# A two-layer streaming encoder on eight cores: inputs laid out by the host, constants on another queue

**Trace summary.** How to read it: one execution, slowest core, us unless ns; L and a number is a source line. 1 busy time by engine, 2 the same in 40 slices (tenths; PEclk the granted TensorE clock), 3 DMA queues, 4 the chain that set the end, 5 groups by cost and what they waited for, 6 DMA issues and landing times.

```text
span 1262.1 us, 21989 instructions; the slowest of 8 cores (1250.3 to 1262.1 us)
## 1 busy us (share of the span) xinstructions
PE 1085.9 (86%) x5888; PEld 445.6 (35%) x5888; DVE 937.9 (74%) x1208; ACT 883.6 (70%) x1215; POOL 189.1 (15%) x229
## 2 busy tenths in 40 slices
PE   3379898898796988988989989989989887898998
PEld 1124343343343333343343343343343342233443
DVE  2086767632354799999999999999999999995332
ACT  2043241235664899999999989989989989886332
POOL 4003545434430000000000000000000001001335
PEclk9689999998899999999999999999999998898999
DMA  9996667650001000000000000000000001900223
GB/s 160 195 209 142 148 152 158 139 129 9 9 1 35 9 10 14 13 10 18 10 10 18 10 9 18 18 1 18 17 10 10 1 2 16 144 1 9 84 76 125
DMA packets 83990, 68.36 MB, mean 54 GB/s; under 512 B 39200, under 2 KB 66848, under 8 KB 83872
## 3 DMA queue, kind: packets, MB, share of 16 engines
q1 hardware_dynamic: 67504, 50.70, 15.6%
q0 software_dynamic: 16368, 16.25, 9.2%
HBM read 66.41 MB, written 16.78 MB: 66 GB/s over the span
## 4 chain that ended last, share of the span: by engine, by line
PE 46%; ACT 17%; issue 15%; DVE 15%; DMA 4%; POOL 1%; DVEq 1%; ACTq 1%; SPq 1%; POOLq 0%
PE ps L503 8%; ACT E L798 7%; PE ps L529 5%; PE ps L457 5%; PE ps L577 5%; PE ps L592 4%; PE ps L563 4%; PE ps L617 4%; ACT spb L805 3%; PE ps L483 3%; DVE ab L1037 3%; PE ps L581 3%; ACT lnv L783 3%; DVE sAB L923 3%; DMA Win<-a_w_in 2%
## 5 line engine op out<-in xcount | busy, mean ns | idle before, releaser
L798 ACT ACTIVATE E<-ps 128x1024 f32<-128x1024 f32 (+1 forms) x320 | 306.5, 958 | 15.3 <-PE ps L581 11.8
L1031 DVE SCALAR_TENSOR_TENSOR ab<-E,gb 128x1024 bf16<-128x1024 f32 (+1 forms) x160 | 178.2, 1114 | 22.1 <-ACT gb L813 18.2
L1021 DVE SCALAR_TENSOR_TENSOR E<-E,U 128x1024 f32<-128x1024 f32 (+1 forms) x160 | 178.5, 1116 | 17.4 <-ACT E L798 3.8
L1037 DVE TENSOR_TENSOR ab<-E,gb 128x1024 bf16<-128x1024 f32 (+1 forms) x160 | 177.3, 1108 | 0.0
L805 ACT ACTIVATE spb<-E 128x1024 bf16<-128x1024 f32 (+1 forms) x160 | 159.4, 996 | 11.6 <-DVE E L1021 10.4
L813 ACT ACTIVATE gb<-ps 128x1024 f32<-128x1024 f32 (+1 forms) x160 | 152.6, 954 | 20.9 <-DVE ab L1037 14.4
L577 PE MATMUL ps<-QT,KT 64*128 64x512 bf16 (+1 forms) x640 | 120.1, 366 | 47.1 <-ACT E L798 39.1
L457 PE MATMUL ps<-xh,Win 128*128 128x512 bf16 x512 | 122.3, 397 | 11.9 <-DMA Win<-a_w_in 8.8
L617 PE MATMUL ps<-ab,Vt 128*64 128x512 bf16 (+1 forms) x704 | 125.4, 368 | 2.7 <-DVE ab L1031 2.2
L592 PE MATMUL ps<-spb,cstb 128*128 128x256 bf16 (+1 forms) x384 | 89.4, 328 | 33.2 <-ACT spb L805 30.5
L323 POOL DMA_DIRECT2D xh<-b_w_out x1 | 0.9, 939 | 702.1 <-PE ps L617 702.1
(11 more groups left out here) (94 smaller groups left out, 1572.2 us busy)
## 6 DMA issues: line engine op xcount, KB each, us to landing
xT_sb<-xT SPq DMA_DIRECT2D x32, 256.0 KB, 11.0
wst<-w_kv SPq DMA_DIRECT2D x64, 128.0 KB, 3.5
wst<-b_w_in SPq DMA_DIRECT2D x64, 128.0 KB, 3.3
outT<-xT_sb SPq DMA_DIRECT2D x32, 256.0 KB, 2.3
Win<-a_w_in POOLq DMA_DIRECT2D x8, 512.0 KB, 28.1
Wout<-a_w_out POOLq DMA_DIRECT2D x1, 2048.0 KB, 71.6
Wgate<-ple_gate_w POOLq DMA_DIRECT2D x1, 2048.0 KB, 88.1
wscr_k<-wsb SPq DMA_DIRECT2D x32, 64.0 KB, 2.7
```

Of the source, the lines that this page charges most:

```text
L798: e.activation(out=dst[:, :, lo:TT], in_=ps[:, 0:2, lo:TT], func=AF.Exp).then_inc(a_e, 1)
L1021: e.scalar_tensor_tensor(E1[n % 2][:, :, lo:TT], E1[n % 2][:, :, lo:TT], 1.0, U0[:, :, lo:TT], ALU.add, ALU.mult).then_inc(v_p, 1)
L1031: e.scalar_tensor_tensor(ab[1][:, :, lo:TT], E1[n % 2][:, :, lo:TT], -1.0, gb[:, :, lo:TT], ALU.add, ALU.mult).then_inc(v_as, 1)
L1037: e.tensor_tensor(ab[0][:, :, lo:TT], E0[n % 3][:, :, lo:TT], gb[:, :, lo:TT], ALU.mult).then_inc(v_ae, 1)
```

**Starting point.**

- median of three executions: 1266.02 us
- profiled execution: its own time, span of its slowest core: 1263.18 us, 1262.1 us
- TensorE busy: 1085.9 us, 86% of the span
- VectorE busy: 937.9 us, 74%
- ScalarE busy: 883.6 us, 70%
- GpSimd busy: 189.1 us, 15%
- GpSimd's DMA queue: packets, MB, share of 16 DMA engines: 16368, 16.25, 9.2%
- the hardware DMA queues: packets, MB, share: 67504, 50.70, 15.6%

**Reference program.**

```python
# per batch element: x (2048, 1024), p (2, 2048, 256)
# layer 0
h = rms_norm(x, a_norm); u, z = split(h @ a_w_in, 2)
pooled = trailing_means(u, windows 2, 4, 8, 16 by 256-channel group) - u
mixed = per_group(pooled @ a_w_group) * a_scale
x = x + (mixed * silu(z)) @ a_w_out
x = x + (p[0] @ ple_w[0]) * sigmoid(x @ ple_gate_w[0])
# layer 1
k, v = split(rms_norm(x, kv_norm) @ w_kv, 2); k = rms_norm(k per head)
q, z = split(rms_norm(x, b_norm) @ b_w_in, 2); q = rms_norm(q per head)
o = stick_breaking_attention(q, k, v)          # 16 heads of 64
x = x + (o * silu(z)) @ b_w_out
x = x + (p[1] @ ple_w[1]) * sigmoid(x @ ple_gate_w[1])
```

**Change tried.** The host stores x, the embeddings p and the layer-0, output, embedding and gate weights in the order in which SBUF holds them, so that one load reads one run per partition. Quarter `g` of `Win` becomes one load (16 KB of f32 per partition) instead of two loads of 1 KB pieces; x tile 0 becomes four loads of 4 KB per partition instead of eight of 2 KB, and each later x tile one load of 16 KB per partition instead of eight loads. The layer-1 weights `w_kv` and `b_w_in` are untouched. The three loads of constants go from SyncE's queue to ScalarE's. GpSimd issues its weight loads first, and clears only the 16 halo columns of `ubuf` instead of all 528.

```diff
-    xT_d = din("xT", [D, S])
-    pT_d = din("pT", [2, PLE, S])
+    xT_d = din("xT", [NTT, 128, NC_, TT])
+    pT_d = din("pT", [2, NTT, 128, 2, TT])
...
-    awin_d = din("a_w_in", [D, 2 * D])
-    awg_d = din("a_w_group", [D, 256])
-    awout_d = din("a_w_out", [D, D])
+    awin_d = din("a_w_in", [4, 128, NC_, 2, 256])
+    awg_d = din("a_w_group", [128, 8, 256])
+    awout_d = din("a_w_out", [128, NC_, D])
...
-    xT = sb("xT_sb", [128, NC_, S], F32, at)
+    xT = sb("xT_sb", [128, NTT, NC_, TT], F32, at)
...
-    Win = sb("Win", [128, NC_, 2 * D], BF16, a0)
+    Win = sb("Win", [128, 4, NC_, 2, 256], BF16, a0)
...
     def sp_program():
         e = nc.sync
-        e.dma_start(out=vecs[:], in_=vecs_d).then_inc(d_vecs, 16)
-        e.dma_start(out=cstb[:], in_=cst_d).then_inc(d_cst, 16)
-        e.dma_start(out=rcf[:], in_=rc_d).then_inc(d_rc, 16)
-        for tt in range(NTT):
-            if tt > 0:
-
-                e.wait_ge(d_win[tt], 32)
-            for c in range(NC_):
-                e.dma_start(out=xap(c, tt), in_=xT_d[c * 128:(c + 1) * 128, tt * TT:(tt + 1) * TT]
-                            ).then_inc(d_x0[c] if tt == 0 else d_x[tt], 16)
+        for i in range(NC_ // 2):
+            e.dma_start(out=xT[:, 0, 2 * i:2 * i + 2, :], in_=xT_d[0, :, 2 * i:2 * i + 2, :]).then_inc(d_x0[i], 16)
+        for tt in range(1, NTT):
+
+            e.wait_ge(d_win[tt], 16)
+            e.dma_start(out=xT[:, tt, :, :], in_=xT_d[tt]).then_inc(d_x[tt], 16)
...
     def pool_program():
         e = nc.gpsimd
-        e.memset(ubuf[:], 0.0).then_inc(g_init, 1)
+        for g in range(4):
+            e.dma_start(out=Win[:, g, :, :, :], in_=awin_d[g]).then_inc(d_win[g], 16)
+            if g == 0:
+                e.dma_start(out=Wg[:], in_=awg_d).then_inc(d_wg, 16)
+
+                e.memset(ubuf[:, :, 0:HALO], 0.0).then_inc(g_init, 1)
+        e.dma_start(out=Wout0[:], in_=awout_d).then_inc(d_wout0, 16)
+        e.dma_start(out=Wple0[:], in_=plew_d[0]).then_inc(d_wple0, 16)
+        e.dma_start(out=Wgate0[:], in_=gate_d[0]).then_inc(d_wgate0, 16)
         e.wait_ge(d_vecs, 16)
         e.tensor_scalar(qgain[:, 0:1], vecs[:, V_QN:V_QN + 1], SB_SCALE, 1.0, ALU.mult, ALU.mult).then_inc(g_init, 1)
-        awin_v = awin_d.rearrange("(kc p) n -> p kc n", p=128)
-        for g in range(4):
-            for h in range(2):
-                c0 = h * D + g * 256
-                e.dma_start(out=Win[:, :, c0:c0 + 256], in_=awin_v[:, :, c0:c0 + 256]).then_inc(d_win[g], 16)
-            if g == 0:
-                e.dma_start(out=Wg[:], in_=awg_d.rearrange("(kc p) n -> p kc n", p=128)).then_inc(d_wg, 16)
...
     def pool_pload(e, layer, tt):
-        for kc in range(2):
-            e.dma_start(out=PL[layer]['pb'][tt % 2][kc], in_=pT_d[layer, kc * 128:(kc + 1) * 128, tt * TT:(tt + 1) * TT]
-                        ).then_inc(d_p[layer][tt % 2], 16)
+        e.dma_start(out=PL[layer]['pb'][tt % 2], in_=pT_d[layer, tt]).then_inc(d_p[layer][tt % 2], 16)
...
     def act_program():
         e = nc.scalar
+        e.dma_start(out=cstb[:], in_=cst_d).then_inc(d_cst, 16)
+        e.dma_start(out=vecs[:], in_=vecs_d).then_inc(d_vecs, 16)
+        e.dma_start(out=rcf[:], in_=rc_d).then_inc(d_rc, 16)
...
```

More of the change, by code:

```diff
@@ L116, in build_program @@
     rc_d = din("rc", [128, 64])
-    awin_d = din("a_w_in", [D, 2 * D])
-    awg_d = din("a_w_group", [D, 256])
-    awout_d = din("a_w_out", [D, D])
+    awin_d = din("a_w_in", [4, 128, NC_, 2, 256])
+    awg_d = din("a_w_group", [128, 8, 256])
+    awout_d = din("a_w_out", [128, NC_, D])
     wkv_d = din("w_kv", [D, 2 * D])
     bwin_d = din("b_w_in", [D, 2 * D])
-    bwout_d = din("b_w_out", [D, D])
-    plew_d = din("ple_w", [2, PLE, D])
-    gate_d = din("ple_gate_w", [2, D, D])
+    bwout_d = din("b_w_out", [128, NC_, D])
+    plew_d = din("ple_w", [2, 128, 2, D])
+    gate_d = din("ple_gate_w", [2, 128, NC_, D])
     out_d = nc.dram_tensor("outT", [D, S], F32, kind="ExternalOutput").ap()
@@ L197, in xap @@
     def xap(c, tt):
-        return xT[:, c, tt * TT:(tt + 1) * TT]
+        return xT[:, tt, c, :]
     rstd = [lnv[0][:], lnv[1][:], lnv[0][:], lnv[1][:], lnv[0][:], lnv[1][:], U0[:, 0, :], U0[:, 1, :]]
@@ L204, in build_program @@
                x1b=[[xh[:, c, :] for c in range(NC_)], [xh_b[:, c, :] for c in range(NC_)]],
-               pb=[[pooled[b][:, k, :] for k in range(2)] for b in range(2)],
+               pb=[pooled[0][:], pooled[1][:]],
                sg=[ubuf[:, i, 0:TT] for i in (0, 1)], tm=[ubuf[:, i, 0:TT] for i in (2, 3)]),
@@ L209, in build_program @@
                     [kq0[c // 4][:, (c % 4) * TT:(c % 4 + 1) * TT] for c in range(NC_)]],
-               pb=[[pc[:, k, :] for k in range(2)], [ab[0][:, k, :] for k in range(2)]],
+               pb=[pc[:], ab[0][:]],
                sg=[lnv[0][:], lnv[1][:]], tm=[U0[:, 0, :], U0[:, 1, :]])]
     d_vecs, d_cst, d_rc = sem("d_vecs"), sem("d_cst"), sem("d_rc")
-    d_x0 = [sem(f"d_x0_{c}") for c in range(NC_)]
+    d_x0 = [sem(f"d_x0_{c}") for c in range(NC_ // 2)]
     d_x = [None] + [sem(f"d_x{tt}") for tt in range(1, NTT)]
@@ L294, in pool_program @@
         e = nc.gpsimd
-        e.memset(ubuf[:], 0.0).then_inc(g_init, 1)
+        for g in range(4):
[6 more added lines that the diff above has]
+        e.dma_start(out=Wgate0[:], in_=gate_d[0]).then_inc(d_wgate0, 16)
         e.wait_ge(d_vecs, 16)
         e.tensor_scalar(qgain[:, 0:1], vecs[:, V_QN:V_QN + 1], SB_SCALE, 1.0, ALU.mult, ALU.mult).then_inc(g_init, 1)
-        awin_v = awin_d.rearrange("(kc p) n -> p kc n", p=128)
-        for g in range(4):
-            for h in range(2):
-                c0 = h * D + g * 256
-                e.dma_start(out=Win[:, :, c0:c0 + 256], in_=awin_v[:, :, c0:c0 + 256]).then_inc(d_win[g], 16)
-            if g == 0:
-                e.dma_start(out=Wg[:], in_=awg_d.rearrange("(kc p) n -> p kc n", p=128)).then_inc(d_wg, 16)
-        e.dma_start(out=Wout0[:], in_=awout_d.rearrange("(kc p) n -> p kc n", p=128)).then_inc(d_wout0, 16)
-        e.dma_start(out=Wple0[:], in_=plew_d[0].rearrange("(kc p) n -> p kc n", p=128)).then_inc(d_wple0, 16)
-        e.dma_start(out=Wgate0[:], in_=gate_d[0].rearrange("(kc p) n -> p kc n", p=128)).then_inc(d_wgate0, 16)
         for r in range(len(ROUNDS)):
@@ L322, in pool_program @@
         e.wait_ge(p_ave, (NC_ - 1) * NS)
-        e.dma_start(out=Wout1, in_=bwout_d.rearrange("(kc p) n -> p kc n", p=128)).then_inc(d_wout1, 16)
-        e.dma_start(out=Wgate1, in_=gate_d[1].rearrange("(kc p) n -> p kc n", p=128)).then_inc(d_wgate1, 16)
-        e.dma_start(out=Wple1, in_=plew_d[1].rearrange("(kc p) n -> p kc n", p=128)).then_inc(d_wple1, 16)
+        e.dma_start(out=Wout1, in_=bwout_d).then_inc(d_wout1, 16)
+        e.dma_start(out=Wgate1, in_=gate_d[1]).then_inc(d_wgate1, 16)
+        e.dma_start(out=Wple1, in_=plew_d[1]).then_inc(d_wple1, 16)
         pool_pload(e, 1, 0)
@@ L446, in pe_front @@
         if tt == 0:
-            e.wait_ge(d_win[g], 32)
+            e.wait_ge(d_win[g], 16)
         for cl in range(2):
@@ L456, in pe_front @@
                         e.wait_ge(v_xh, NC_ * tt + kc + 1)
-                    ins = e.matmul(ps[:, k % 4, :], Win[:, kc, z * D + c * 128:z * D + (c + 1) * 128], xh[:, kc, :],
+                    ins = e.matmul(ps[:, k % 4, :], Win[:, g, kc, z, cl * 128:(cl + 1) * 128], xh[:, kc, :],
                                    start=(kc == 0), stop=(kc == NC_ - 1))
@@ L491, in pe_ple @@
         if n == 0:
-            e.wait_ge(d_p[layer][tt % 2], 32 * (tt // 2 + 1))
+            e.wait_ge(d_p[layer][tt % 2], 16 * (tt // 2 + 1))
             e.wait_ge(a_x1b, 32 * layer + NC_ * (tt + 1))
@@ L499, in pe_ple @@
         for kc in range(2):
-            ins = e.matmul(ps[:, ba, :], B['wple'][:, kc, n * 128:(n + 1) * 128], B['pb'][tt % 2][kc], start=(kc == 0), stop=(kc == 1))
+            ins = e.matmul(ps[:, ba, :], B['wple'][:, kc, n * 128:(n + 1) * 128], B['pb'][tt % 2][:, kc, :], start=(kc == 0), stop=(kc == 1))
         ins.then_inc(p_ple, 1)
@@ L687, in act_sq @@
         if k == 0:
-            e.wait_ge(d_x0[c], 16)
+            e.wait_ge(d_x0[c // 2], 16)
         elif k < NTT:
             if c == 0:
-                e.wait_ge(d_x[tt], 16 * NC_)
+                e.wait_ge(d_x[tt], 16)
         else:
@@ L1093, in prep_inputs @@
     vecs[:, V_QN] = np.tile(f(b_q_norm[0]), 2)
+    rows = lambda w: np.ascontiguousarray(f(w).reshape(-1, 128, w.shape[-1]).transpose(1, 0, 2))
     shared = {
@@ L1097, in prep_inputs @@
         "rc": _CONSTS[1],
-        "a_w_in": f(a_w_in[0]),
-        "a_w_group": f(a_w_group[0]).reshape(D, 256),
-        "a_w_out": f(a_w_out[0]),
+        "a_w_in": np.ascontiguousarray(f(a_w_in[0]).reshape(NC_, 128, 2, 4, 256).transpose(3, 1, 0, 2, 4)),
+        "a_w_group": rows(f(a_w_group[0]).reshape(D, 256)),
+        "a_w_out": rows(a_w_out[0]),
         "w_kv": f(w_kv),
         "b_w_in": f(b_w_in[0]),
-        "b_w_out": f(b_w_out[0]),
```

(9 more changed lines are left out.)

**Effect.** New time over old: 0.9925, so faster.

The changed kernel takes 0.9925 of the time of the kernel before (95% interval 0.9903 to 0.9947), which on the median of before, 1262.17 us over 20 executions, is 9.5 us. The forecast was a gain of 19 us. The changed kernel's own median over 20 executions is 1259.07 us; it lies closer to that of before because in some executions pairs of cores were granted a lower clock, as cores 4 and 5 were in the profiled one (0.95 instead of 0.97), and the ratio leaves out the executions that this slowed most.

A forecast was written before the change was run, and what follows sets the result against it. Loads were taken to bound the first 95 us; TensorE's start on tile 1 comes 18 to 20 us earlier and nearly all reaches the end: 1266 - 19 = 1247 us, between 1233 and 1262.

The forecast's parts named there:

- a late x tile 1 holds TensorE: First 95 us, bound by loads: TensorE waits 15.99 us for the squares of x tile 1, whose loads follow quarter 1.
- a start gained on tile 1 reaches the end: From 100 us TensorE is busy 46 of 50 us, so nearly all of an earlier start should reach the end.
- the 6.8 us of issuing that the forecast struck out: Loads of x tile 1: one issue instead of 6.8 us of them, after quarter 1 has landed.
- The embeddings and the second layer's weights: Loads that land ahead of need; no gain was counted from them.
- the weights' long pieces bring x tile 1 at 42 to 44 us: Start of the kernel: weights at 163 GB/s instead of 122, x tile 1 at 42 to 44 us instead of 62.
- the 14 us of transfer for x tile 1: Transfer of x tile 1 after its single issue, shared with the weights: about 14 us; before, 18.31 us.
- quarter 1 at about 28 us: Projection weight: quarter 0 at about 17 to 19 us, quarter 1 some 10 us later at 28.
- 18 to 20 us off tile 1: TensorE's start on tile 1 of the projection: 18 to 20 us earlier, through the earlier x tile 1.
- the way to a slower kernel: x tile 0 starved beside 16 KB weight pieces, near 36 us instead of 17; about 1273 us; slower by over 2%: 0.04.
- starting the weight loads earlier is a gain of its own: Start of GpSimd's queue: weight loads no longer wait behind its clearing of 3.62 us, counted among what is gained.
- GpSimd's clearing of 3.6 us: Clearing of 3.62 us on GpSimd that stood ahead of the weight loads before and no longer does.

**Why the prediction was right in direction and twice too large.**

**The main cause.** The gain of 9.5 us (ratio 0.9925) comes from the loads of x, not from those of the weights: with the layout and loads of x alone put into the kernel before, the ratio was 0.9930 (0.9901 to 0.9958). TensorE works in program order and cannot go on with tile 0 of the projection until the squares of x tile 1 are there, and in the mean of the cores those began at 58.8 us before and at 47.5 with x alone changed. The 11.3 us are three terms with x alone changed: the eight loads of the tile are issued over 6.8 us, one load is not; quarter 1 of the weight, which the loads wait for, lands 2.0 us sooner; and from the last issue on the tile takes 13.7 us instead of 16.2. In the whole change the squares began at 48.1 us, 10.7 us sooner: the issuing gives the same 6.8 us, quarter 1 lands 6.3 us sooner, and the tile then takes 2.5 us longer than before. In every kernel that was run tile 1 starts 29.5 to 30.3 us after these squares.

**Right: where it binds, and that it reaches the end.** The forecast said that a late x tile 1 holds TensorE, and that a start gained on tile 1 reaches the end. Tile 1 started 10.8 us earlier in the mean (88.3 to 77.6 us), and 8.6 us of that were left in the mean span of the undisturbed cores (1256.7 to 1248.1). The direction was no luck: the 6.8 us of issuing that the forecast struck out did go. The embeddings and the second layer's weights gave nothing that the runs can tell, as forecast, since x alone already has the whole ratio.

**Wrong: that the weights' long pieces bring x tile 1 at 42 to 44 us.** This is the step that failed: the 14 us of transfer for x tile 1 were too little beside long pieces of weight. The forecast put quarter 1 at about 28 us and allowed 14 us for x tile 1 behind it. Quarter 1 did land at 29.4 us, but x tile 1 then took 18.7 us and was there at 48.1. With the weight back in 1 KB pieces and the rest of the change kept, quarter 1 landed at 32.2 us, x tile 1 took 14.3 us and was there at 46.5; the ratio was 0.9934. While x tile 1 was on its way, core 3 moved 1.16 MB of weight beside it with short pieces and 1.88 MB with long ones, weight that nobody waited for yet. Over all queues the rate from 25 to 50 us rose, from 198 to 217 GB/s; a rate that rises for all loads together was taken for a rate of the one load that binds.

**Also wrong: that TensorE would be ready for it.** The forecast's sum took 18 to 20 us off tile 1 and left x tile 0 in it as early as before; its lateness stood only in the way to a slower kernel. In the changed kernel x tile 0 held TensorE's first matmul on the projection weight back to 30.1 us instead of 23.3, so that quarters 0 and 1 ended at 48.4 us in the mean and TensorE then waited 0.7 us for x tile 1. My estimate from these times is that x tile 1 at 42 to 44 us would have gained no more than that 0.7 us; the forecast needed both loads early, and no run had both.

**Wrong: that starting the weight loads earlier is a gain of its own.** The forecast counted GpSimd's clearing of 3.6 us as time ahead of the weights. Issuing the weights first, as the only change, gave 1.0033: quarter 1 landed at 37.4 us instead of 35.8, and the squares of x tile 0 ended 6.5 us later. x tile 0 and the weights then shared the engines from the start: from 5 to 10 us core 3 moved 0.24 MB on the queue of x instead of 0.95. By 35 us that queue had moved the same 2.44 MB and the weights only 2.94 MB instead of 3.19; why the two together move less is not shown.

**The way to a slower kernel: its mechanism came, its price did not.** The forecast named it: x tile 0 in 4 KB pieces starved beside 16 KB pieces of weight. It did come late, the last squares at 25.8 us against 17.4, and one load of 16 KB per partition brought the whole tile by 16.9 us on core 3. But by itself it cost next to nothing at the end, because x tile 1 was the later of the two, if only by 0.7 us. With x tile 0 in that one load TensorE started 3.7 us earlier and tile 1 0.5 us earlier. With no weight load before x tile 0 had landed, TensorE started 7.1 us earlier, but quarter 1 landed 3.7 us later, and the ratio was 0.9937. The danger was real one tile further on: with x tiles 1 to 3 cut into 2 KB pieces beside the long weight pieces, x tile 1 came at 77.0 us and the kernel took 1.0159 of the time of before.

From 25 to 50 us x moved 0.48 MB in 2 KB pieces and 2.53 MB in 16 KB pieces beside the same long pieces of weight. The Trainium skill, page "DMA: Bandwidth & Descriptors", section "Queues, rings and completion order", says that each DMA engine goes round the queues it has work for and takes a whole packet from one before the next. The traces agree in direction; how many pieces an engine takes at a turn no run here shows.

In the kernel before the issue of the eight loads took 6.8 us against 16.2 us of transfer after the last of them, and it was the largest of the three terms. The Trainium skill, same page ("DMA: Bandwidth & Descriptors"), section "Issuing engines are not separate DMA queues", calls the time to issue a DMA "usually small relative to the DMA itself"; here it was not.

**What to carry to other kernels.**

When several queues load at once, ask which load binds next and make its pieces at least as long as those of the loads beside it; longer pieces and earlier issues for loads that nobody waits for took time from the one that binds here (18.7 us for x tile 1 instead of 14.3, and quarter 1 1.6 us later). A load that waits for a semaphore and is then issued in eight parts pays the issue on the critical path; issue it as one. A higher rate over all queues is no gain until the landing of the binding load has moved. Before you count on an earlier landing, check when its reader comes free: in the changed kernel that was at 48.4 us, 0.7 us before it went on.

**What was not expected of the hardware.**

- Loads issued sooner can land later: with the weight loads first in GpSimd's order quarter 1 was issued 3.1 us sooner and landed 1.6 us later in the mean, with the DMA engines full from 5 to 40 us in both kernels (share 1.18 on core 3).
- The length of the pieces sets a queue's share strongly: x tile 1, 2 MB, took 13.7 us in 16 KB pieces beside 1 KB pieces of weight, 18.7 us beside 16 KB pieces, and on core 3 still 43.73 us after its last issue in 2 KB pieces beside 16 KB ones.

That last number is in the chain of the kernel with x tiles in eight loads, core 3 (start, length, what):

```profile
33.96 43.73 DMA xT_sb<-xT
```
